# The start of the expert stage: router bias rows first, high parts sorted ahead of low parts, first slots copied from the banks

**Trace summary.** One profiled execution on the slowest core, in us unless ns is written; L12 is line 12 of the kernel. 1 busy time (PEld: TensorE's weight loads), 2 busy tenths in 40 slices (PEclk: granted clock), 3 DMA queues, 4 the chain that ended last, 5 costly groups with the idle time before them and its releaser, 6 DMA issues.

```text
span 1222.4 us, 20643 instructions
## 1 busy us (share of the span) xinstructions
PE 1151.3 (94%) x8460; PEld 972.6 (80%) x8460; DVE 670.0 (55%) x1227; ACT 526.5 (43%) x919; POOL 104.1 (9%) x166
## 2 busy tenths in 40 slices
PE   6999989999999999999999999799988799999996
PEld 4888888999999888878999999788877655555543
DVE  4555557888754655367788864656554551111114
ACT  5444454655543543554565554445453211111113
POOL 6000000000000000000030000000000021222210
PEclk9999989999999899989999999899997799999999
DMA  9444346777455355255676556354229199999993
GB/s 294 128 170 156 115 132 195 223 215 224 160 174 184 104 173 171 71 173 173 178 228 180 172 182 173 108 145 119 70 93 376 49 379 419 416 417 417 416 385 112
DMA packets 199513, 252.67 MB, mean 207 GB/s; under 512 B 19808, under 2 KB 179084, under 8 KB 187132
## 3 DMA queue, kind: packets, MB, share of 16 engines
q1 hardware_dynamic: 185312, 223.55, 53.8%
q0 software_dynamic: 13744, 27.67, 6.5%
q10 hardware_dynamic: 363, 0.14, 0.0%
HBM read 273.34 MB, written 11.53 MB: 233 GB/s over the span
## 4 chain that ended last, share of the span: by engine, by line
PE 75%; DMA 7%; DVE 7%; ACT 4%; issue 4%; POOL 1%; DVEq 0%; ACTq 0%; POOLq 0%
PE ps L805 18%; PE ps L806 16%; PE ps L807 16%; PE ps L2585 5%; DMA wo<-in_w_exp_gate,wrow 3%; PE ps L2598 3%; DMA wo<-in_w_exp_up,wrow 2%; PE ps L747 2%; ACT whi L777 2%; DMA wo<-in_w_exp_down,wrow 2%; PE ps L2188 2%; DVE wlo L786 1%; PE ps L2255 1%; PE ps L2189 1%; PE ps L2577 1%
## 5 line engine op out<-in xcount | busy, mean ns | idle before, releaser
L805 PE MATMUL ps<-xhi,whi 128*128 128x272 f32 (+2 forms) x1424 | 429.2, 301 | 21.0 <-DVE xlo L801 10.9
L806 PE MATMUL ps<-xlo,whi 128*128 128x272 f32 (+2 forms) x1424 | 413.5, 290 | 0.0
L807 PE MATMUL ps<-xhi,wlo 128*128 128x272 f32 (+2 forms) x1424 | 411.6, 289 | 0.0
L786 DVE TENSOR_TENSOR wlo<-raw,whi 128x2048 fp32r<-128x2048 f32 (+1 forms) x115 | 259.4, 2256 | 161.1 <-ACT whi L777 161.0
L805 PEld LDWEIGHTS ps<-xhi,whi 128*128 128x128 f32 x1424 | 274.8, 193 | 35.5 <-issue 26.4
L777 ACT ACTIVATE whi<-raw 128x2048 fp32r<-128x2048 f32 (+1 forms) x115 | 216.3, 1881 | 151.2 <-PE ps L807 151.1
L806 PEld LDWEIGHTS ps<-xlo,whi 128*128 128x128 f32 x1424 | 274.4, 193 | 0.9 <-issue 0.5
L807 PEld LDWEIGHTS ps<-xhi,wlo 128*128 128x128 f32 x1424 | 274.1, 192 | 0.0
L805 PE MATMUL ps<-hhi,whi 128*128 128x272 f32 (+1 forms) x352 | 100.6, 286 | 0.7 <-DVE wlo L786 0.6
L806 PE MATMUL ps<-hlo,whi 128*128 128x272 f32 (+1 forms) x352 | 100.2, 285 | 0.0
L807 PE MATMUL ps<-hhi,wlo 128*128 128x272 f32 (+1 forms) x352 | 99.9, 284 | 0.0
(11 more groups left out here) (446 smaller groups left out, 1722.9 us busy)
## 6 DMA issues: line engine op xcount, KB each, us to landing
raw<-in_w_up SPq DMA_DIRECT2D x88, 512.0 KB, 5.1
raw<-in_w_in SPq DMA_DIRECT2D x33, 1024.0 KB, 5.4
ada<-in_w_ada POOLq DMA_DIRECT2D x48, 512.0 KB, 5.1
raw<-in_w_down SPq DMA_DIRECT2D x16, 896.0 KB, 4.6
raw<-in_w_exp_gate SPq DMA_DIRECT2D x10, 1024.0 KB, 11.6
raw<-in_w_exp_up SPq DMA_DIRECT2D x10, 1024.0 KB, 15.4
raw<-in_w_out SPq DMA_DIRECT2D x8, 1024.0 KB, 4.9
raw<-in_w_down SPq DMA_DIRECT2D x8, 1024.0 KB, 5.2
```

Source lines behind the costliest of these rows:

```text
L786: dve.tensor_tensor(wlo[SLOT[n]][:, 0:nk, :], raw[n % RAW][:, 0:nk, :], whi[SLOT[n]][:, 0:nk, :].bitcast(F32), ALU.subtract).then_inc(s_w_ ...
L805: pe.matmul(dst, ah, bh, start=first, stop=False, **kw)
L806: pe.matmul(dst, ah, bl, start=False, stop=False, **kw)
L807: return pe.matmul(dst, al, bh, start=False, stop=last, **kw)
```

**Timings so far.**

| what | value |
| --- | --- |
| measured time, median of 3 | 1223.33 us (1223.27 to 1225.65) |
| the profiled execution | 1224.1 us, span 1222.4 us |
| PE busy | 1151.3 us (94%) |
| DVE busy | 670.0 us (55%) |
| ACT busy | 526.5 us (43%) |
| moved by DMA | 252.67 MB, mean 207 GB/s |

**Task.**

```python
def hierarchical_moe(h, w_rg, b_rg, w_re, b_re, w_gate, w_up, w_down):
    tok = h.reshape(-1, D)                      # 256 x 1024
    g_prob = softmax(tok @ w_rg + b_rg)         # 4 groups
    g_w, g_idx = lax.top_k(g_prob, 1)
    e_logits = (tok @ w_re + b_re).reshape(N, 4, 8)
    e_sel = e_logits[jnp.arange(N), g_idx[:, 0]]
    e_w, e_idx = lax.top_k(softmax(e_sel), 2)
    e_w = e_w / jnp.sum(e_w, axis=-1, keepdims=True)
    weights = g_w * e_w
    expert = (g_idx * 8 + e_idx).reshape(-1)    # 512 rows
    order = jnp.argsort(expert)
    xs = tok[order // 2]                        # rows sorted by expert
    sizes = jnp.bincount(expert, length=32)
    hg = lax.ragged_dot(xs, w_gate, sizes)
    hu = lax.ragged_dot(xs, w_up, sizes)
    ys = lax.ragged_dot(silu(hg) * hu, w_down, sizes)
    out = einsum('nkd,nk->nd', ys[inv].reshape(N, 2, D), weights)
```

**Patch.** The one-row bias products open the router's PSUM groups instead of closing them. The places are made right after the rank sums, ahead of the low parts and of the gates' first steps. The sorting uses the banks in another order, and for the first four parts takes all high-part products first, then the low-part ones. The first pair's slots are copied straight out of the sorting banks, at offset 0 and at a register offset, before each copy to `Xs`; the wait for all of `Xs` moves to pair 1.

```diff
--- before.py
+++ after.py
@@ -71,7 +71,7 @@
 HG_BANK = [5, 7]
 RESID_BANK = [(0, 3), (6, 7)]
 LAST_BANK = [(1, 2), (0, 3)]
-SORT_BANK = [0, 1, 2, 3, 4, 5, 7, 6]
+SORT_BANK = [4, 5, 7, 6, 0, 1, 2, 3]
 HEADS = [0, 4, 1, 5, 2, 6, 3, 7]
 CW = 256
 RAW = 4
@@ -1381,8 +1381,14 @@
                 for t in range(2):
                     act.wait_ge(s_htk.sem, s_htk.after(h, t))
                     act.activation(htk_hi[:, t, 512 * h:512 * h + 512], ps[2 * t + h][:, :], ACT.Copy).then_inc(s_htk_hi.sem, s_htk_hi.event(h, t))
+            act.wait_ge(s_offs.sem, s_offs.after(0))
+            at_1 = act.value_load(offi[0:1, 1:2], min_val=0, max_val=T2)
             for k in range(0, KT, 2):
                 act.wait_ge(s_sorted.sem, s_sorted.after(k))
+                act.activation(xsl[:, 0, 0, k, :], ps[SORT_BANK[k]][:, 0:CAP], ACT.Copy)
+                o = act.activation(xsl[:, 0, 1, k, :], ps[SORT_BANK[k]][:, bass.ds(at_1, CAP)], ACT.Copy)
+                if k == KT - 2:
+                    o.then_inc(s_slot_a.sem, s_slot_a.event(0))
                 act.activation(Xs[:, k, 0:SLOTS], ps[SORT_BANK[k]][:, :], ACT.Copy).then_inc(s_xs_even.sem, s_xs_even.event(k))
                 if k == 4:
                     for t in range(2):
@@ -1391,7 +1397,7 @@
 
             def take_a(p):
 
-                if p == 0:
+                if p == 1:
                     act.wait_ge(s_xs_even.sem, s_xs_even.after(KT - 2))
                     act.wait_ge(s_xs_odd.sem, s_xs_odd.after(KT - 1))
                     act.wait_ge(s_consts.sem, s_consts.after("third"))
@@ -1423,7 +1429,6 @@
                     act.wait_ge(s_scat[y % 2], 16 * (y // 2 + y % 2))
                 act.activation(Yb[:, y % 2, 0:512], ps[4 + 2 * (y % 2)][:, :], ACT.Copy).then_inc(s_y_left.sem, s_y_left.event(y))
 
-            take_a(0)
             take_a(1)
             for p in range(NPAIR + 1):
                 f, q, kind = phase_at(p)
@@ -1451,6 +1456,8 @@
                     act.wait_ge(s_w_used.sem, s_w_used.after(("gb", 0, PAIRS[p][1]), 0))
                     if p >= 1:
                         act.wait_ge(s_hu.sem, s_hu.after(p - 1))
+                    if p == 0:
+                        act.wait_ge(s_sorted.sem, s_sorted.after(KT - 1))
                     act.activation(sg[:, :], ps[p % 2][:, 0:256], ACT.Silu).then_inc(s_silu.sem, s_silu.event(p))
                 if p + 2 < NPAIR:
                     take_a(p + 2)
@@ -2002,12 +2009,6 @@
             dve.tensor_tensor(picked[:, :, :], OH[:, :, 0, :], OH[:, :, 1, :], ALU.add).then_inc(s_picked.sem, s_picked.event())
             dve.wait_ge(s_moe_sums.sem, s_moe_sums.after("counted"))
             dve.tensor_copy(nbS[:, :], ps[6][0:NEXP, 0:P]).then_inc(s_count_copied.sem, s_count_copied.event())
-            gate_parts()
-            for h in range(2):
-                for t in range(2):
-                    dve.wait_ge(s_htk_hi.sem, s_htk_hi.after(h, t))
-                    cs = slice(512 * h, 512 * h + 512)
-                    dve.tensor_tensor(htk_lo[:, t, cs], ps[2 * t + h][:, :], htk_hi[:, t, cs].bitcast(F32), ALU.subtract).then_inc(s_htk_lo.sem, s_htk_lo.event(h, t))
             dve.wait_ge(s_moe_sums.sem, s_moe_sums.after("ranked"))
             for t in range(2):
                 ra = ps[4 + t][:, 0:2 * NEXP].rearrange("p (k e) -> p k e", k=2)
@@ -2016,20 +2017,30 @@
             r(o)
             r(dve.tensor_reduce(rp[:, :, :, :].rearrange("p t j k -> p (t j k)"), prod[:, :, :, :, :].rearrange("p t j k e -> p (t j k) e"), AX_X, ALU.add))
             for t in range(2):
-                o = dve.tensor_scalar(place[:, t, :], iota[:, :], rp[:, t, 0, 1:2], None, ALU.is_equal)
-            r(o)
-            for t in range(2):
+                r(dve.tensor_scalar(place[:, t, :], iota[:, :], rp[:, t, 0, 1:2], None, ALU.is_equal))
                 dve.scalar_tensor_tensor(place[:, t, :], iota[:, :], rp[:, t, 1, 1:2], place[:, t, :].bitcast(F32), ALU.is_equal, ALU.add).then_inc(s_place.sem, s_place.event(t))
             dve.tensor_copy(offi[:, 0:NEXP], ps[6][:, P:P + NEXP]).then_inc(s_offs.sem, s_offs.event(0))
             dve.tensor_copy(offn[:, :, :].rearrange("p k e -> p (k e)"), ps[6][:, P:P + 2 * NEXP]).then_inc(s_offn.sem, s_offn.event())
+            for h in range(2):
+                for t in range(2):
+                    dve.wait_ge(s_htk_hi.sem, s_htk_hi.after(h, t))
+                    cs = slice(512 * h, 512 * h + 512)
+                    dve.tensor_tensor(htk_lo[:, t, cs], ps[2 * t + h][:, :], htk_hi[:, t, cs].bitcast(F32), ALU.subtract).then_inc(s_htk_lo.sem, s_htk_lo.event(h, t))
+            gate_parts()
             back_to_tokens()
+            dve.wait_ge(s_offs.sem, s_offs.after(0))
+            at_1 = dve.value_load(offi[0:1, 1:2], min_val=0, max_val=T2)
             for k in range(1, KT, 2):
                 dve.wait_ge(s_sorted.sem, s_sorted.after(k))
+                dve.tensor_copy(xsl[:, 0, 0, k, :], ps[SORT_BANK[k]][:, 0:CAP])
+                o = dve.tensor_copy(xsl[:, 0, 1, k, :], ps[SORT_BANK[k]][:, bass.ds(at_1, CAP)])
+                if k == KT - 1:
+                    o.then_inc(s_slot_b.sem, s_slot_b.event(0))
                 dve.tensor_copy(Xs[:, k, 0:SLOTS], ps[SORT_BANK[k]][:, :]).then_inc(s_xs_odd.sem, s_xs_odd.event(k))
 
             def take_b(p):
 
-                if p == 0:
+                if p == 1:
                     dve.wait_ge(s_xs_even.sem, s_xs_even.after(KT - 2))
                     dve.wait_ge(s_xs_odd.sem, s_xs_odd.after(KT - 1))
                     dve.wait_ge(s_consts.sem, s_consts.after("third"))
@@ -2087,7 +2098,6 @@
                 dve.scalar_tensor_tensor(wrow[:, :], wrow_f[:, :], -129.0, wskip[:, :], ALU.add, ALU.add).then_inc(s_over.sem, s_over.event())
                 row_of(1, found[0:CAP, 0::2, 2], found[CAP:P, 1::2, 2], slice(NEXP // 2, len(Y_ORDER)))
 
-            take_b(0)
             take_b(1)
             for p in range(NPAIR + 1):
                 f, q, kind = phase_at(p)
@@ -2539,12 +2549,12 @@
             pe.wait_ge(s_logged.sem, s_logged.after(("n5",)))
             for i in range(4):
                 drained(pe, ("out2", 0, i))
+            for t in range(2):
+                pe.matmul(ps[4 + t][:, 0:36], ones_1[0:1, :], rows44[0:1, 0:36], start=True, stop=False)
             for k in range(KT):
                 pe.wait_ge(s_shifted.sem, s_shifted.after(k))
                 for t in range(2):
-                    pe.matmul(ps[4 + t][:, 0:36], XN[:, k, P * t:P * t + P], wr[:, k, :], start=(k == 0), stop=False)
-            for t in range(2):
-                o = pe.matmul(ps[4 + t][:, 0:36], ones_1[0:1, :], rows44[0:1, 0:36], start=False, stop=True)
+                    o = pe.matmul(ps[4 + t][:, 0:36], XN[:, k, P * t:P * t + P], wr[:, k, :], start=False, stop=(k == KT - 1))
             o.then_inc(s_routed.sem, s_routed.event())
             for h in range(2):
                 for t in range(2):
@@ -2566,15 +2576,29 @@
                 pe.matmul(ps[4 + t][:, NEXP:2 * NEXP], nbS[:, :], tri[0:NEXP, 0:NEXP], start=False, stop=True)
             pe.matmul(ps[6][:, P:P + NEXP], nbS[:, :], tri[0:NEXP, 0:NEXP], start=True, stop=True)
             pe.matmul(ps[6][:, P + NEXP:P + 2 * NEXP], nbS[:, :], ident[0:NEXP, 0:NEXP], start=True, stop=True).then_inc(s_moe_sums.sem, s_moe_sums.event("ranked"))
+            def sort_part(k, src, t, u):
+
+                return pe.matmul(ps[SORT_BANK[k]][:, :], src[:, t, k::KT], place[:, t, :], start=(u + t == 0), stop=(u + t == 2))
+
+            for h in range(2):
+                for t in range(2):
+                    pe.wait_ge(s_htk_hi.sem, s_htk_hi.after(h, t))
             for t in range(2):
                 pe.wait_ge(s_place.sem, s_place.after(t))
+                for k in range(3):
+                    sort_part(k, htk_hi, t, 0)
+            pe.wait_ge(s_offn.sem, s_offn.after())
+            for t in range(2):
+                sort_part(3, htk_hi, t, 0)
             pe.wait_ge(s_htk_lo.sem, s_htk_lo.after(1, 1))
-            for k in range(KT):
-                if k == KT - 1:
-                    pe.wait_ge(s_offn.sem, s_offn.after())
+            for k in range(4):
+                for t in range(2):
+                    o = sort_part(k, htk_lo, t, 1)
+                o.then_inc(s_sorted.sem, s_sorted.event(k))
+            for k in range(4, KT):
                 for u, src in enumerate((htk_hi, htk_lo)):
                     for t in range(2):
-                        o = pe.matmul(ps[SORT_BANK[k]][:, :], src[:, t, k::KT], place[:, t, :], start=(u + t == 0), stop=(u + t == 2))
+                        o = sort_part(k, src, t, u)
                 o.then_inc(s_sorted.sem, s_sorted.event(k))
 
             def halves_wide(kind, bank, x, weights, ab, between=None):
@@ -2615,6 +2639,8 @@
                 if kind == "ga":
                     pe.wait_ge(s_slot_a.sem, s_slot_a.after(p))
                     pe.wait_ge(s_slot_b.sem, s_slot_b.after(p))
```

(4 more changed lines are left out.)

**Predicted.** The prediction took one transfer-free chain, router to first expert pair, as the bound, then the DMA engines. Bias, sorting and slot terms start the first pair 5.1 us earlier: 1223.3 less 5.1 is 1218.2 us, range 1216.6 to 1220.3.

**After the run.** The edit hardly moved the run time (-0.46%).

The changed kernel takes 1219.93 us (1217.18 to 1220.97), the kernel before, timed beside it, 1225.23 us (1221.96 to 1228.51). The ratio is 0.9954, 95% interval 0.9941 to 0.9967: 5.3 us between the medians. The change is faster; forecast were 1218.2 us within 1216.6 to 1220.3. The forecast took its 5.1 us off 1223.33; the kernel before, timed again beside the changed one, had a median 1.9 us above that, so the absolute time lies 1.7 us above the forecast while the difference is 0.2 us from it. The profiled execution took 1218.79 us, span 1217.1 us.

What follows compares the result with a forecast made beforehand.

Steps and rivals of the forecast that it cites:

- slot term: Between sorting's end and first pair: offset loaded ahead and two narrow copies leave about 0.6 us instead of 2.6.
- might lag: VectorE has little room after the low parts; a lag of 0.5 us there was put inside the range.
- sorting term: Places before low parts, eight high-part products meanwhile, 24 left: sorting ends at 967.0 to 968.8, taken 967.5, instead of 970.6.
- One step of the working: On VectorE, low parts end about 5.1 us after the rank sums, at 961.1 on the old clock, bias gain in.
- the 27.1 forecast: The first expert pair starts near 968.1 on the old clock, 5.1 us earlier.
- bias term: Bias products, 1.01 us behind the last router product, move into time when TensorE waits for input: 1.0 us off.
- Reaches the end whole: What the first expert pair gains, 5.1 us, should reach the kernel's end whole.
- the limit there: After the first pair the DMA engines limit the expert stage; everything hangs on when the first buffers come free.

**Why the prediction was right, and where a step missed.**

**The main cause.** The chain from the router to the first expert pair got shorter, which is 3.8 of the 5.3 us: the first pair starts 28.38 us after the first router product instead of 32.17, in the two traces compared, and 26.94 in a second trace of the changed kernel. TensorE's 18 rank sums ran at a granted clock of 0.94 in the kernel before, and in the changed kernel at 0.50 in the first trace and 1.00 in the second. Two parts of the change carry the gain. With the first slots taken out of `Xs` again, and all else kept, the kernel took 1222.1 us instead of 1219.9, and the distance from sorting to first pair went from 0.49 back to 2.60 us. With the sorting in its old order, and all else kept, it took 1223.4 us: TensorE idled 6.34 us for the low parts and made 32 products in 10.72 us, instead of 24 in 6.27. The 95% intervals of the three ratios overlap (0.9954 for the change, 0.9966 and 0.9981 without the one part and the other), so the sizes rest on the traces and the medians together.

**The slot term was right.** Forecast were 0.6 us between sorting and first pair instead of 2.6; it was 0.49. The copies are 64 columns wide (0.22 us each), and the offset is in its register by then. VectorE, which the prediction feared might lag, was idle for 1.02 us before the last part.

**The sorting term was right in kind and too large for the trace compared.** The forecast had the sorting end at 967.0 to 968.8 us, 967.5 taken, on the clock of the trace before; it ended at 968.5, and the router had begun 0.4 us earlier, so 968.9 in the forecast's terms. The 24 last products were to take 5.9 us and took 6.27: the 5.90 us that the prediction read held 23 recorded products, and 24 of them make 6.2. What failed is the term ahead of them: the prediction took the rank sums as in the kernel before, 2.55 us at a granted clock of 0.94, and moved everything by the bias rows' 1.0 us. In the trace after they took 4.41 us at 0.50, and places and low parts came later by most of that. Where the clock was full, in the second trace of the changed kernel, the sorting ended 26.4 us after the first router product, as forecast (967.5 - 941.04 = 26.5).

One step of the working contradicts itself. The prediction had the low parts end "about 5.1 us after the rank sums, at 961.1". The rank sums of the trace before ended at 955.55, less 1.0 for the bias rows 954.5, and 5.1 us later is 959.6. In both traces of the changed kernel the low parts ended 6.2 us after the rank sums (956.01 to 962.21 and 952.59 to 958.78). So the interval was 1.1 us too short, and the time that went into the sum was near the measured interval: 954.5 + 6.2 = 960.7.

**Whose clock is that?** Not of the change alone: in a second trace of the unaltered changed kernel the rank sums took 2.47 us at full clock, and the first pair came after 26.94 us, close to the 27.1 forecast (968.1 - 941.04). Against 32.17 and 32.18 us in two traces of the kernel before, both with a high clock there, that is 5.2 us less, where 5.1 were forecast. The clock was half in five of seven traces with the bias rows first, and in none of three with them last, which is too few to say that the moved rows do nothing to it. The two of the seven with full clock are also those whose router began earliest, at 938.9 and 939.1 us against 940.6 to 942.4; of the three with the rows last one began at 941.0 and still had the full clock. What decides it stays open. TensorE idles for 1 us ahead of the rank sums in either case. The Trainium skill, "TensorE: Matmul & The Clock Gate", Part 1, says that "the default state is throttled, and activity releases the throttle". Busy time alone did not release it here: in all ten traces TensorE was busy without a gap from 943 to 949 us, on router products and transposes, at a granted clock of 0.50. The same part says that the number of slow matmuls at a kernel's start differs between runs of one kernel; in the middle of this kernel the two traces of the unaltered changed kernel show the like, with 4.41 and 2.47 us for the same 18 products.

**The bias term is not confirmed by the times.** One microsecond was counted for bias rows in front. In the traces the stretch from router to rank sums is 0.9 to 1.0 us shorter with them in front. In the times it can't be found: alone in the kernel before they gave 1225.0 us, a ratio of 1.0001 (0.9985 to 1.0016), and put back last in the changed kernel 1220.4 us against 1219.9 and 1218.6 in two timings of the changed kernel. The interval of the first holds no change and a gain of 1 us alike, so the times neither show the term nor refute it.

**"Reaches the end whole" holds for what the change moved, not in general.** The forecast had the expert stage move one for one with its first pair. With 7.9 us of products added in front of it, the end came 4.4 us later, with 15.7 us added 11.9 to 13.2 us later; the stage from first pair to end was 245.8 and 246.1 us long in those traces, against 248.1 to 248.7 in the four other traces whose slots come from the banks. So the stage gives back some 2 to 4 us of a large delay, about the same for both sizes, and varies by 0.6 us among those four traces.

**The limit of the stage.** The prediction called the DMA engines the limit there. They were full, 408 and 414 GB/s from 1000 to 1190 us in the traces after and before, but TensorE was close to its limit as well: busy 183.6 and 182.8 us of the same 190. Behind the first pair TensorE waited for transfers only at the weights of the overflow experts (`wo`), in the kernel before and in the changed one (total, times, longest):

```profile
PE ps L2585 <- DMA wo<-in_w_exp_gate,wrow: 2.8, 4, 1.2
PE ps L2585 <- DMA wo<-in_w_exp_up,wrow: 2.5, 3, 1.1
PE ps L2598 <- DMA wo<-in_w_exp_down,wrow: 2.0, 2, 1.1
```

```profile
PE ps L2609 <- DMA wo<-in_w_exp_up,wrow: 2.9, 3, 1.4
PE ps L2609 <- DMA wo<-in_w_exp_gate,wrow: 2.1, 2, 1.3
PE ps L2622 <- DMA wo<-in_w_exp_down,wrow: 1.4, 2, 0.8
```

That is 7.3 us before and 6.4 after; with 7.9 us of products added it was 4.5, with 15.7 us added 4.4. The stage less these waits takes 241.9 us before, 241.7 after, and 241.3 to 242.1 in all ten traces (less also what a half clock added to the first pair in two of them, and with one wait of 1.4 us at a `wo` product that one profile puts down to a slot copy). So in these traces the stage is a part of steady length, which moved one for one with its start, plus 4.4 to 7.3 us of waits for weights, which did not: with the added products the stage was 2.3 and 2.0 us shorter than in the changed kernel's first trace, and 1.9 and 2.0 of that lie in the waits. Why these weights land sooner after a later start was not settled.

**The total came out right partly by sums that offset.** Of the 5.3 us, 3.8 lie ahead of the first pair in the traces, where 5.1 were forecast. The rest is 0.4 us ahead of the router, which differs between executions of one kernel (its first product came at 939.1 and 940.6 us in two traces of the changed kernel), and 1.1 us behind the first pair's start, which nothing in the forecast stood for. So the agreement of 5.3 with 5.1 us is in part luck. Behind the start the kernel before needed 249.2 and 249.5 us in two traces, the changed kernel 248.1 and 248.7. Two other traces with slots out of `Xs`, less what a half clock added to their first pair, come to 249.0 and 249.1. This microsecond goes with the way the first slots are taken in these traces. 0.9 of it lies in the waits for the overflow experts' weights, 6.4 us instead of 7.3; in other traces of these two groups they came to 6.5 to 7.0 and 7.0 to 7.3 us. What makes these weights land earlier stays open.

**What to carry to other kernels.**

Ahead of a stage that is fed by full buffers and keeps TensorE nearly busy, time saved on the chain to its first use shows at the end, less what the stage's waits for transfers give back; find that chain in the trace and take out of it what only shares an engine with it, here a conversion that no one needs yet and wide copies of which the first user needs 64 columns. Taking a wait apart pays when the engine that waited gets work for it: moving the low parts behind the places gained on the sorting only with the high-part products put into the gap. A term of one microsecond on TensorE isn't safe where its clock changes between executions; take the clock of such a stretch from several traces before adding it to a sum.

**What the runs showed of the hardware that was not expected.**

- The granted clock of the same 18 small products differs between executions of one kernel: 0.50 (4.41 us) and 1.00 (2.47 us).
- Of four traces with a pause of 2.6 us between sorting and first pair, all with the clock full as the pause began, two went on at full clock (3.67 us for the first pair's products) and two at 0.68 and 0.71 (5.36 and 5.10 us). In all six traces with a pause of 0.5 us the clock stayed full. So the direct copies save, in two of these four executions, 1.4 to 1.7 us more than the 2.1 us by which they shorten the pause.
- TensorE was busy for 6 us on end, from 943 to 949 us, at a granted clock of 0.50 in all ten traces, on router products with 36 columns and then transposes.
- A stage of 248.1 to 248.7 us from its own first product, with the DMA engines at some 410 GB/s for most of it, took 245.8 and 246.1 us when it began 8 or 16 us later, and its waits for the overflow experts' weights fell from between 6.4 and 7.0 us to 4.5 and 4.4 us.
